# Expert weights of a mixture of experts in quarters and halves of the contraction

### Which function is being tuned?

```python
def hierarchical_moe(h, w_router_group, w_router_expert, w_exp_gate, w_exp_up, w_exp_down):
    ...
    y = jnp.zeros((b * s, dm), jnp.float32)
    for g in range(N_EXPERT_GROUPS):
        hg = jnp.einsum('td,edf->tef', ht, w_exp_gate[g])
        hu = jnp.einsum('td,edf->tef', ht, w_exp_up[g])
        act = jax.nn.silu(hg) * hu * combine[:, g, :, None]
        y = y + jnp.einsum('tef,efd->td', act, w_exp_down[g])
    return y.reshape(b, s, dm)
```

### Which lines change?

Gate and up weights are stored and loaded in units of 1 MB that hold a quarter of the contraction of two experts, and down weights in units that hold half of the contraction of two experts. Before, a unit was half of the contraction of one expert (gate and up) or all of one expert (down). Each quarter has a semaphore for its landing, and frees its buffer for the batch after next as soon as its own gate-up matmuls are through (`gu_quarter`). The gather is issued in quarters too, between the quarters of gate-up, and its copies are made by ScalarE and VectorE in turn. The down products go over the half of the contraction first and the half of the output second, and wait for each half of the weights by itself. The calls that load ahead keep their numbers, which now name quarters, or pairs of experts in a half, in the same memory.

```diff
@@ -121,9 +121,9 @@
 
 
         take = region(GU0, DN)
-        gu_w = [[take(KD, 2 * F) for _ in range(BATCH)] for _ in range(2)]
+        gu_w = [[[take(BATCH // 2, KD // 4, 2 * F) for _ in range(2)] for _ in range(4)] for _ in range(2)]
         take = region(DN, HIGH)
-        dn_first = [take(F // P, D) for _ in range(BATCH)]
+        dn_first = [take(BATCH // 2, D) for _ in range(4)]
         ring_at = DN - RING * UNIT
         ring = [columns(ring_at + i * UNIT, ring_at + (i + 1) * UNIT) for i in range(RING)]
 
@@ -145,9 +145,9 @@
         selwT = take(NT, P)
         zero = take(P)
         take = region(COLS - (BATCH - 1) * UNIT, COLS)
-        dn_w = [dn_first, [take(F // P, D) for _ in range(BATCH - 1)]]
+        dn_w = [dn_first, [take(BATCH // 2, D) for _ in range(3)]]
         take = region(high_pre, COLS)
-        dn_w[1].append(take(F // P, D))
+        dn_w[1].append(take(BATCH // 2, D))
         take = region(HIGH + N_CST + N_CVEC, high_pre)
         rmask = take(NT, E)
         comb = take(NT, E)
@@ -395,23 +395,23 @@
             for n in range(RING, 13):
                 unit(n, n % RING)
 
-            def load_gate_up(trip, i, q, fresh, experts=range(BATCH), halves=range(2)):
-
-                for kh, e in [(kh, e) for kh in halves for e in experts]:
-                    which = i * (2 * BATCH) + q * BATCH + e
-                    ks = slice(kh * KD // 2, (kh + 1) * KD // 2)
-                    if not fresh and e == 0:
-                        sp.wait_ge(S("gu_used" if kh else "gu_half_used"), 2 * trip + q)
-                    sp.dma_start(gu_w[q][e][:, ks], wgu[bass.ds(which, 1)].rearrange("a p k f -> p (a k) f")[:, ks]).then_inc(
-                        S(f"gu_landed{q}{kh}"), 16)
-
-            def load_down(trip, i, q, fresh, experts=range(BATCH)):
-                for e in experts:
-                    which = i * (2 * BATCH) + q * BATCH + e
-                    if not fresh and e == 0:
+            def load_gate_up(trip, i, q, fresh, quarters=range(4)):
+
+                for j in quarters:
+                    if not fresh:
+                        sp.wait_ge(S("gu_quarter"), 4 * (2 * trip + q) + j + 1)
+                    for pair in range(2):
+                        which = i * 16 + q * 8 + 2 * j + pair
+                        sp.dma_start(gu_w[q][j][pair], wgu[bass.ds(which, 1)].rearrange("a p (e k f) -> p (a e) k f", e=2, k=2)
+                                     ).then_inc(S(f"gu_landed{q}{j}"), 16)
+
+            def load_down(trip, i, q, fresh, parts=range(4)):
+                for j in parts:
+                    which = i * 8 + q * 4 + j
+                    if not fresh and j == 0:
                         sp.wait_ge(S("dn_out"), 2 * (2 * trip + q - 1))
-                    sp.dma_start(dn_w[q][e], wd[bass.ds(which, 1)].rearrange("a p k f -> p (a k) f")).then_inc(
-                        S(f"dn_landed{q}"), 16)
+                    sp.dma_start(dn_w[q][j], wd[bass.ds(which, 1)].rearrange("a p (e f) -> p (a e) f", e=2)).then_inc(
+                        S(f"dn_landed{q}{j // 2}"), 16)
 
             def load(trip, i, q, fresh):
                 load_gate_up(trip, i, q, fresh)
@@ -473,7 +473,7 @@
                     with sp.Fori(0, NBATCH // 2) as i:
                         load(b * (NBATCH // 2) + i, i, 0, False)
                         load(b * (NBATCH // 2) + i, i, 1, False)
-            sp.wait_ge(S("gu_used"), passes * NBATCH)
+            sp.wait_ge(S("gu_quarter"), passes * (4 * NBATCH) + 4)
             sp.dma_start(gple, gain3[1]).then_inc(S("ld_gple"), 16)
             sp.dma_start(wpp_sb, wpp).then_inc(S("ld_ple"), 16)
             sp.dma_start(pT_sb, pT).then_inc(S("ld_ple"), 16)
@@ -907,7 +907,8 @@
 
             pe.wait_ge(S("passes_ready"), 1)
             passes = pe.value_load(npass_i[0:1, 0:1], min_val=1, max_val=NPASS)
-            for name in ("ysb0_ready", "ysb1_ready", "batch_done", "gu_used", "gu_half_used"):
+            pe.sem_inc(S("gu_quarter"), 8)
+            for name in ("ysb0_ready", "ysb1_ready", "batch_done"):
                 pe.sem_inc(S(name), 1)
             with pe.Fori(0, passes) as b:
                 with pe.Fori(0, NBATCH // 2) as i:
@@ -915,25 +916,35 @@
                         trip = b * (NBATCH // 2) + i
                         done = 2 * trip + q
                         pe.wait_ge(S("sel_ready"), done + 1)
-                        pe.wait_ge(S("ysb0_ready"), done + 1)
-                        pe.wait_ge(S("ysb1_ready"), done + 1)
-                        for k in range(KD):
-                            for t in range(NT):
-                                m = mm(ps[:, 4 + k // 4, (k % 4) * P:(k % 4 + 1) * P], h2[:, t, k * P:(k + 1) * P],
-                                       sel[:, q, t], start=t == 0, stop=t == NT - 1)
-                            if k % 4 == 3:
-                                m.then_inc(S("gath_out"), 1)
-                        for k in range(KD):
-                            if k % (KD // 2) == 0:
-                                kh = k // (KD // 2)
-                                pe.wait_ge(S(f"gu_landed{q}{kh}"), 16 * BATCH * (trip + 1))
-                                pe.wait_ge(S(f"gath{kh}_ready"), done + 1)
-                            if k == KD // 2:
-                                m.then_inc(S("gu_half_used"), 1)
-                            for e in range(BATCH):
-                                m = mm(ps[e * SLOTS:(e + 1) * SLOTS, 6], hg[:, k, e * SLOTS:(e + 1) * SLOTS],
-                                       gu_w[q][e][:, k], start=k == 0, stop=k == KD - 1)
-                        m.then_inc(S("gu_used"), 1)
+
+                        def gather(j):
+                            if j < 2:
+                                pe.wait_ge(S(f"ysb{j}_ready"), done + 1)
+                            else:
+                                pe.wait_ge(S(f"gath{j - 2}_ready"), 2 * done + 1)
+                            for k in range(2 * j, 2 * j + 2):
+                                for t in range(NT):
+                                    m = mm(ps[:, 4 + j % 2, (k % 2 + 2 * (j // 2)) * P:(k % 2 + 2 * (j // 2) + 1) * P],
+                                           h2[:, t, k * P:(k + 1) * P], sel[:, q, t], start=t == 0, stop=t == NT - 1)
+                            m.then_inc(S("gath_out"), 1)
+
+                        def gate_up(j):
+                            pe.wait_ge(S(f"gu_landed{q}{j}"), 32 * (trip + 1))
+                            pe.wait_ge(S(f"gath{j % 2}_ready"), 2 * done + j // 2 + 1)
+                            for k in range(2 * j, 2 * j + 2):
+                                for e in range(BATCH):
+                                    m = mm(ps[e * SLOTS:(e + 1) * SLOTS, 6], hg[:, k, e * SLOTS:(e + 1) * SLOTS],
+                                           gu_w[q][j][e // 2][:, e % 2, k % 2], start=k == 0, stop=k == KD - 1)
+                            m.then_inc(S("gu_quarter"), 1)
+
+                        gather(0)
+                        gather(1)
+                        gate_up(0)
+                        gather(2)
+                        gate_up(1)
+                        gather(3)
+                        gate_up(2)
+                        gate_up(3)
                         pe.wait_ge(S("selw_ready"), done + 1)
                         for t in range(NT):
                             m = tr(ps[:, 7, t * P:(t + 1) * P], selw[:, t])
@@ -942,14 +953,16 @@
                         for f in range(F // P):
                             m = tr(ps[:, 7, T + f * P:T + (f + 1) * P], act[:, f * P:(f + 1) * P])
                         m.then_inc(S("actT_out"), 1)
-                        pe.wait_ge(S(f"dn_landed{q}"), 16 * BATCH * (trip + 1))
                         pe.wait_ge(S("actT_ready"), done + 1)
-                        for hf in range(2):
-                            for f in range(F // P):
+                        for f in range(F // P):
+                            pe.wait_ge(S(f"dn_landed{q}{f}"), 32 * (trip + 1))
+                            for hf in range(2):
                                 for e in range(BATCH):
                                     m = mm(ps[e * SLOTS:(e + 1) * SLOTS, 4 + hf], actT[:, f, e * SLOTS:(e + 1) * SLOTS],
-                                           dn_w[q][e][:, f, hf * 512:(hf + 1) * 512], start=f == 0, stop=f == F // P - 1)
-                            m.then_inc(S("dn_out"), 1)
+                                           dn_w[q][2 * f + e // 2][:, e % 2, hf * 512:(hf + 1) * 512], start=f == 0,
+                                           stop=f == F // P - 1)
+                                if f == F // P - 1:
+                                    m.then_inc(S("dn_out"), 1)
                         pe.wait_ge(S("selwT_ready"), done + 1)
                         for hf in range(2):
                             pe.wait_ge(S(f"ysb{hf}_ready"), done + 2)
@@ -1224,14 +1237,20 @@
             a.wait_ge(S("route_second"), 1)
```

(27 more changed lines are left out.)

### Where does the old version spend its time?

The page is one execution under the profiler, slowest core; times in us unless marked ns, Lnnn a source line. Parts: engine busy times, 40 slices in busy tenths (PEclk is TensorE's granted clock), DMA queues, the critical chain, the costliest instruction groups (busy, mean ns, idle before and its releaser), DMA issues.

```text
span 677.8 us, 9726 instructions
## 1 busy us (share of the span) xinstructions
PE 602.9 (89%) x4074; PEld 458.3 (68%) x4074; DVE 265.9 (39%) x421; ACT 214.8 (32%) x308; POOL 108.4 (16%) x83
## 2 busy tenths in 40 slices
PE   6999999899899999989999998799999678686995
PEld 5887789788789999988888987534444132331374
DVE  4269852732623533396362654410111011010364
ACT  2532324132203544345556543111202001110454
POOL 1000050330206000035456700000000000000220
PEclk9999999999999999999999998799999898888898
DMA  8533110000025757516334999869999999999901
GB/s 315 203 124 125 63 62 2 22 41 2 0 71 202 287 187 283 186 29 222 99 152 163 397 417 401 337 250 421 422 422 422 422 421 422 422 422 419 381 0 63
DMA packets 23364, 157.61 MB, mean 233 GB/s; under 512 B 2720, under 2 KB 2848, under 8 KB 4896
## 3 DMA queue, kind: packets, MB, share of 16 engines
q1 hardware_dynamic: 23328, 157.10, 58.8%
HBM read 156.04 MB, written 1.05 MB: 232 GB/s over the span
## 4 chain that ended last, share of the span: by engine, by line
PE 59%; SPq 16%; DVE 10%; DMA 5%; ACT 3%; issue 3%; POOL 3%; DVEq 0%; ACTq 0%
SPq L405 11%; PE ps L515 7%; PE ps L580 5%; SPq L413 5%; PE ps L771 5%; PE ps L762 5%; PE ps L805 4%; DMA mem_high<-wd 4%; PE ps L497 4%; PE ps L877 3%; PE ps L991 3%; PE ps L643 3%; PE ps L934 3%; PE ps L659 2%; PE ps L922 2%
## 5 line engine op out<-in xcount | busy, mean ns | idle before, releaser
L1004 ACT ACTIVATE mem_low<-ps 128x512 f32<-128x512 f32 (+1 forms) x93 | 51.8, 587 | 151.0 <-PE ps L497 38.2
L934 PE MATMUL ps<-mem_low,mem_high 128*32 128x512 f32 x512 | 66.3, 670 | 16.0 <-DMA mem_low<-wgu 16.0
L1310 POOL TENSOR_TENSOR part<-mem_low,part 128x512 fp32r<-128x512 f32 x40 | 55.9, 1397 | 142.3 <-ACT part L1004 140.0
L1004 ACT ACTIVATE mem_high<-ps 128x512 f32<-128x512 f32 (+1 forms) x48 | 24.8, 516 | 127.2 <-PE ps L922 45.8
L934 PEld LDWEIGHTS ps<-mem_low,mem_high 128*32 128x32 f32 x512 | 16.9, 120 | 58.8 <-issue 38.1
L805 PE MATMUL ps<-part 128*128 128x256 f32 x384 | 50.1, 286 | 0.0
L805 PEld LDWEIGHTS ps<-part 128*128 128x128 f32 x384 | 47.1, 191 | 0.2
L1004 ACT ACTIVATE part<-mem_low 128x2048 fp32r<-128x2048 f32 x22 | 41.9, 1905 | 12.7 <-DMA mem_low<-stream 12.7
L580 PE MATMUL ps<-mem_high,mem_low 128*128 128x256 f32 x192 | 44.1, 382 | 1.0 <-ACT mem_low L1004 1.0
L1303 POOL TENSOR_TENSOR mem_low<-mem_low,mem_high 128x512 f32<-128x512 f32 x20 | 24.0, 1210 | 124.1 <-ACT mem_low L1004 110.1
L515 PE MATMUL ps<-mem_high,mem_low 128*128 128x256 f32 x192 | 42.3, 378 | 0.0
(11 more groups left out here) (250 smaller groups left out, 935.1 us busy)
## 6 DMA issues: line engine op xcount, KB each, us to landing
mem_low<-wgu SPq DMA_DIRECT2D x64, 1024.0 KB, 25.8
mem_low<-stream SPq DMA_DIRECT2D x41, 1024.0 KB, 5.0
mem_high<-wd SPq DMA_DIRECT2D x16, 1024.0 KB, 26.2
mem_low<-wd SPq DMA_DIRECT2D x16, 1024.0 KB, 24.9
mem_low<-wpg SPq DMA_DIRECT2D x4, 1024.0 KB, 23.7
mem_low<-gain SPq DMA_DIRECT2D x3, 512.0 KB, 22.9
mem_high<-crw SPq DMA_DIRECT2D x1, 1280.0 KB, 14.9
mem_low<-xT SPq DMA_DIRECT2D x4, 256.0 KB, 3.8
```

The lines of the kernel that those rows point to most:

```text
L934: m = mm(ps[e * SLOTS:(e + 1) * SLOTS, 6], hg[:, k, e * SLOTS:(e + 1) * SLOTS], gu_w[q][e][:, k], start=k == 0, stop=k == KD - 1)
L1004: return A(o, i, ACT.Copy, scale=scale)
L1310: ins = Pg.tensor_tensor(low[:, cs], whole[:, cs], high[:, cs].bitcast(F32), ALU.subtract)
```

### How long did it take before?

| | us |
|---|---|
| median of three runs | 681.06 |
| the profiled execution | 679.71 |
| its span | 677.8 |
| TensorE busy | 602.9 (89%) |
| VectorE busy | 265.9 (39%) |
| ScalarE busy | 214.8 (32%) |
| GpSimd busy | 108.4 (16%) |
| gather, 256 matmuls (L922), busy | 32.4 |
| gate and up, 512 matmuls (L934), busy | 66.3 |
| gate and up, idle before, for weights | 16.0 |

### What happened to the run time?

New time over old: 0.9932, so faster.

The changed kernel takes 676.83 us (median of 20 runs, 674.27 to 681.52), and the kernel before 681.84 us in its 20 runs (679.18 to 686.39). The ratio is 0.9932, with a 95% interval of 0.9913 to 0.9952, so it is faster by 0.7%. The profiled execution took 674.95 us, with a span of 673.2 us.

What follows compares the result with a forecast made beforehand. The prediction took weight transfers to bound the expert stage. An earlier restart (3.9 us) and fewer down products after the last landing (2.2) sum to 6.1 us off 679.71 (673.6) or 681.06 (675.0); it took 674.0 us, range 671 to 678.

Steps and rivals of the forecast that it cites:

- the transfers bound the stage at about 420 GB/s: Expert stage: weight transfers set its time, at 420 GB/s between 600 and 628 us, while TensorE waits.
- the rate would not suffer: Weight stream: same bytes in 1 MB transfers keep their rate; the feared 5% loss would cost 9 us, ending about 684.
- the restart moves 3.9 us: Hole at batch 0: first gate-up quarter frees a buffer at 442.0, not 445.93 us; stream restarts and ends 3.9 us sooner.
- the term: After the last landing: only half of the down products is left, saving 1.9 to 3.5 us, most likely 2.2.
- The price of a half at the low clock: Last down products: a half behind a wait costs about 3.4 us at the low clock, 1.8 at full.
- The sum: Whole kernel: 3.9 us from the earlier restart plus 2.2 us after the last landing, 6.1 us off.
- the larger chance, 0.52: Whole kernel: chance of faster by over 1%, against 0.43 for within 1% and 0.05 for slower by over 1%.

### Why was the prediction nearly right, and which step missed?

**Main cause.** The kernel became 5.0 us faster (681.84 to 676.83 us) because the stream of expert weights, whose last landing sets the end, stands still for less time when the expert stage begins. Before, the queue had run dry at about 437 us and got its next transfer 9.94 us after batch 0's gather started, when half of gate-up was through. Now the first quarter comes free, and the next transfer is issued, 5.31 us after it. TensorE itself waits for weights only from the fifth batch on (from the sixth in the changed kernel), but from its restart on the stream is full, at 421 to 423 GB/s from 450 to 600 us. From the restart to the last landing it takes the same time in both kernels, 182.71 and 182.76 us, so the shift arrives at the end. With the buffers released by halves in an otherwise unchanged new kernel the median was 679.54 us (ratio to the kernel before 0.998), and with all gathers ahead of gate-up 678.47 us, which is not clear of the noise by itself, but the restart came 3.02 us later. With both undone, and the down products held for all of their weights as well, it was 682.28 us, which is the time of the kernel before (ratio 1.0006). Undoing either of the two orders gives back a part of the gain, because it makes the first release wait for more of TensorE's work.

**What the prediction had right.** That the transfers bound the stage at about 420 GB/s and go on to do so (422 GB/s after). That the rate would not suffer from the new order of the buffers or from the wait ahead of each pair of transfers. That the restart moves 3.9 us: it moved 4.19 us in the two traces, and 4.63 us if both are counted from the start of the gather. The forecast had put the end of the first gate-up quarter at 6.0 us after the gather's start, and it was 5.2 us, since the clock rose earlier: that quarter took 1.92 us, not 2.9. The size of this difference is the luck of one execution. In three other runs with the same order of the gather the quarter ended 5.5, 5.5 and 6.5 us after the start, and took 2.34, 2.22 and 2.83 us.

**The step that missed.** The prediction said that with only half of the down products left behind the last landing "1.9 to 3.5 saved, most likely 2.2" us. The stretch from the last landing to the first product of the embedding's gate shrank by 0.53 us, from 19.43 to 18.90 us. Holding the down products for both halves of the weights again brought back 19.43 us, and left the median at 676.87 us. Two other executions that kept the half-by-half products took 18.14 us (with the release by halves) and 17.63 us (with the gathers first). So the term was worth 0.5 to 1.8 us up to that product, and not 2.2. There are two reasons.

- The price of a half at the low clock was nearly right (3.64 us, forecast 3.4). Forgotten was what runs behind it. Before, the low clock was paid within the 5.34 us of the whole down products, and the scatter ran at full clock in 3.70 us. In the changed kernel TensorE had done its work in shorter pieces with waits of 1.4 to 1.8 us between them, and the granted clock stands at 0.50 from 622 to 630 us: the half costs 3.64 us and the scatter 4.87 us. That is 8.51 us instead of 9.04 us for the two. With the waits of the last batch filled by products whose results are not used, the clock stayed at 1.00 and the two took 1.93 and 3.70 us. The Trainium skill (Perfetto Trace Analysis, Matmul Optimizations) says that the matmul engine scales its power by use, so that matmuls should come back to back in batches; these two traces agree with it. The shorter pieces do not always bring the low clock: with the gathers first TensorE had waits of 1.3 to 2.3 us in the last batch, and still ran at the full clock behind the last landing.
- Even with the full clock the term had a cap. In the run with filled waits, and in the one with the gathers first, the gate of the embedding started 17.63 us after the landing. That is 1.8 us sooner than in the kernel before. The products alone would have given 3.4 us (9.04 less 5.63), but the chain over the first gate weights, ScalarE's squares and VectorE's normalised rows ends last then, with the transposes waiting 1.29 us for it. This chain starts with a transfer: ScalarE's copy of the first gate weights begins 6.9 to 7.0 us after the last landing, in the kernel before (635.59 and 628.64 us) and the changed one (631.48 and 624.50 us) alike. Of the 1.8 us some 0.7 are lost again behind the gate's first product (why was not looked into), so that from the last landing to the end of the span it is 48.1 us, against 49.2 us before. At full clock the term was worth 1.1 us to the end, and 0.5 us in the trace of the changed kernel (48.7 us).

**Where the miss of 2.8 us (676.8 against 674.0) comes from.** The sum was 6.1 us and the gain 5.0 us: 1.1 us, which is 1.7 us too much in the tail (2.2 less 0.53) against 0.7 us too little in the restart as counted from the gather (4.63 less 3.9), within 0.2 us. The two errors partly cancel, which is luck. The other 1.7 us are in the base. 674.0 stood for a kernel before of 680.1 us, between one profiled execution (679.71) and a median of three (681.06), and the median of 20 runs is 681.84 us. For this reason, too, the larger chance, 0.52, went to a gain of over 1%: the sum of 6.1 us is itself only 0.9% of the time before, and the measured gain is 0.7%.

### What carries over to other kernels?

When a saturated stream of transfers sets the end, look for the time in which it stands still and ask what single release restarts it: here an earlier release in batch 0 gave 4.6 of the 5.0 us in the traces. Let the first piece that frees a buffer need as little work ahead of it as it can. When work is moved from behind the last landing to ahead of it, price also what follows at the clock that TensorE will then have, and find the next chain that ends there before the full half is booked as a gain. That chain can hang on the next transfer of the same queue, as here on the first gate weights.

### What the hardware did that was not expected

- The length of the one wait ahead of a group does not tell at which clock it runs. In the changed kernel a wait of 2.96 us was followed by a gate-up quarter at full clock (584.72, 1.92 us), one of 1.43 us by half of the down products at full clock (594.66, 1.92 us), and one of 1.83 us by the same half at the low clock (624.50, 3.64 us). What the products before the wait ran at does not tell either: they had been slow ahead of the second of these (589.78, 3.45 us) as well as ahead of the third (619.59, 3.08 us).
- Most of the scatter between executions seems to arise ahead of the change. In the traces of the changed kernel and its variants the gather of batch 0 starts anywhere from 434.73 to 441.18 us, with the same code before it, while the transfers from the restart to the last landing stay within 0.4 us (182.67 to 183.04 us). The execution that starts the gather at 441.18 us, with filled waits in the last batch, took 679.59 us, and the others of that kernel as little as 674.81 us. What shifts the earlier stages was not looked into.
- The transfers ran at 420 to 422 GB/s in both kernels. The Trainium skill (Perfetto Trace Analysis, Roofline) names about 435 GB/s as what the 16 DMA engines allow to a core that is alone; the trace agrees with a rate near it.
